# Stick-breaking values as high and low halves per head, projections on three banks, down products three behind

### What is the reference?

```python
h = rms_norm(x, norm_mix_g)                      # x: 1024 x 1024, float32
proj = h @ w_in                                  # q, k, v of two attentions, two gates
y_diff = differential_attention(...)             # 4 heads, two softmax maps each
# stick-breaking attention, 8 heads of 64:
z = jnp.einsum('bqhd,bkhd->bhqk', qb, kb) * scale
log_keep = jnp.where(causal, log_sigmoid(-z), 0.0)
after = cumsum(log_keep, axis=3, reverse=True) - log_keep
w = jnp.where(causal, jnp.exp(log_sigmoid(z) + after), 0.0)
y_sb = jnp.einsum('bhqk,bkhd->bqhd', w, v)
merged = gate_d * (y_diff @ w_branch_diff) + gate_s * (y_sb @ w_branch_sb)
x = x + merged @ w_out
up = rms_norm(x, norm_ffn_g) @ w_ffn_up          # 2 x 2816 wide
x = x + (gelu(causal_conv3(up[:, :F])) * up[:, F:]) @ w_ffn_down
out = rms_norm(x, norm_final_g)
```

### What was edited?

Values of the stick-breaking heads are kept as a float32r high half (ScalarE) and low half (VectorE), the two halves of one head side by side as 128 columns. The weights are written twice by ScalarE, rounded (`WX[..., 0, :]`) and in f32, and VectorE subtracts for their low half. A tile's product is two float32r matmuls, one per head, each of 128 x 128 value halves by the head's high and low weights (2 x 130 columns), into banks 7 and 3; all four cross products come out, and `y_of` adds three of them. The product stands ahead of the scores in a step. Bank 3 is thereby taken from the projections after the last but two stick-breaking keys, which go round three banks; the stick-breaking values are projected bank by bank over both weight halves, and a `diff_out` slot's two products share a bank. The down product runs three behind, and the last splits are placed between the last down products. `WX`, `YT` and the value tiles `VS` are new; waits and a smaller DMA scratch, which follow from this, are left out.

```diff
@@ -57,6 +57,7 @@
+DOWN_LAG = 3
@@ -104,9 +105,9 @@
-        if f >= 2:
-            one("down", f - 2)
-    s.extend([("down", f) for f in range(NF - 2, NF)])
+        if f >= DOWN_LAG:
+            one("down", f - DOWN_LAG)
+    s.extend([("down", f) for f in range(NF - DOWN_LAG, NF)])
@@ -229,6 +236,8 @@
+        WX = sbuf(three, "WX", [P, 3, 2, 2 * Q], f32r)
+        YT = sbuf(three, "YT", [P, 2, Q])
@@ -371,25 +379,27 @@
         groups, group_of = [], {}
-        turn = 0
+        turn, turns, sb_from = 0, 4, SLOTS.index(("K", "s", 2))
         for n, s in enumerate(SLOTS[:FIRST_OUT]):
+            if n == sb_from:
+                turn, turns = groups[-1][4] + 1, 3
             if s[0] == "K":
...
                     group_of[n, c] = len(groups)
-                    groups.append(("K", s[1], s[2], c, (turn + c) % 4))
+                    groups.append(("K", s[1], s[2], c, (turn + c) % turns))
                 turn += 2
...
                     group_of[n, b] = group_of[n - 1, b] = len(groups)
-                    groups.append(("V", s[1], s[2], b, (6, 7, 4, 5)[b] if s[1:3] == ("d", 0) else (turn + b) % 4))
+                    groups.append(("V", s[1], s[2], b, (6, 7, 4, 5)[b] if s[1:3] == ("d", 0) else (turn + b) % turns))
+                turn += 4
             elif s[0] == "diff_out":
-                for c in range(2):
-                    group_of[n, c] = len(groups)
-                    groups.append(("diff_out", None, 2 * s[1] + c, 0, (turn + c) % 4))
-                turn += 2
+                group_of[n, 0] = len(groups)
+                groups.append(("diff_out", None, s[1], 0, turn % turns))
+                turn += 1
             elif s[0] in ("Q", "gate"):
                 group_of[n, 0] = len(groups)
-                groups.append((s[0], s[1], s[-1], 0, turn % 4))
+                groups.append((s[0], s[1], s[-1], 0, turn % turns))
                 turn += 1
@@ -429,12 +439,16 @@
             in_reach = sum(1 for m in SPLIT if m < n + RAW_A)
-            his, los = split_to(min(done_or_begun + PAIRS - 1, in_reach, SPLIT.index(LAST_VALUE) + 1))
+            whole = SLOTS[n][:2] == ("V", "s")
+            held = whole and SLOTS[n][3]
+            his, los = split_to(min(done_or_begun + PAIRS - 1 - held, in_reach, SPLIT.index(LAST_VALUE) + 1))
             steps.extend(his)
...
                 los = []
-            parts = 4 if kind in "KV" and n > 1 else 1
+            parts = 8 * SLOTS[n][3] if whole else 4 if kind in "KV" and n > 1 else 1
+            if not parts:
+                steps.extend(los)
             for part in range(parts):
@@ -546,11 +560,12 @@
-            ahead = ("down", f - 1) if f else ("b", B_GROUP + 1)
+            spare = f + B_GROUP >= NF
+            ahead = ("down", f - DOWN_LAG + 1 + spare) if f + 1 >= DOWN_LAG else ("b", f + B_GROUP + 1)
...
-            steps += los[:1] + his[1:]
+            steps += los[:1] + his[1:2]
@@ -560,13 +575,15 @@
-            steps += los[1:]
-            if f >= 2:
+            steps += his[2:] + los[1:]
+            if f >= DOWN_LAG:
...
-        steps += [("gelu", NF - 1), ("product", NF - 1)] + his + los
-        for f in range(NF - 2, NF):
+        steps += [("gelu", NF - 1), ("product", NF - 1)]
+        for f in range(NF - DOWN_LAG, NF):
...
+            steps += his[:1] + los[:1]
+            his, los = his[1:], los[1:]
@@ -602,6 +619,13 @@
+        def value_his(u, k):
+            return VS[u][:, k, :, :].rearrange("p a (r s c) -> p (a r) s c", r=2, s=2)[:, :, 0, :]
+        def value_los(u, k):
+            return VS[u][:, k, :, :].rearrange("p a (r s c) -> p (a r) s c", r=2, s=2)[:, :, 1, :]
@@ -741,9 +765,11 @@
                             k = 2 * part + x
-                            last = act.activation(VB[i][:, k, :], PS[:, b, x * 256:(x + 1) * 256], ACT.Copy,
-                                                  scale=rr[:, 2, k:k + 1])
-                        last.then_inc(p_evv, 1)
+                            to, got = VB[i][:, k, :], PS[:, b, x * 256:(x + 1) * 256]
+                            if fam == "s":
+                                to, got = value_his(i, k), got.rearrange("p (h c) -> p h c", h=4)
+                            last = act.activation(to, got, ACT.Copy, scale=rr[:, 2, k:k + 1])
+                        last.then_inc(v_hi if fam == "s" else p_evv, 1)
                     elif kind == "Q":
@@ -814,15 +840,13 @@
                         act.wait_ge(b_ar, x + 1)
+                        act.activation(WX[:, x % 3, 0, :], WF[:, x % 3, :], ACT.Exp).then_inc(b_wh, 1)
+                        act.wait_ge(b_wh, x + 1)
                         act.activation(WF[:, x % 3, :], WF[:, x % 3, :], ACT.Exp).then_inc(b_we, 1)
...
                         act.activation(AB[:, x % 2, :], AB[:, x % 2, :], ACT.Ln, bias=1.0).then_inc(b_ln, 1)
-                def y_last():
-                    act.wait_ge(b_av, NT)
-                    act.activation(Y[0:64, NH + NPAIR - 1, :], PS[0:64, 7, 0:Q], ACT.Copy).then_inc(b_yl, 1)
 
@@ -973,6 +997,14 @@
                     if kind == "V":
+                        if fam == "s":
+                            dve.wait_ge(v_hi, 4 * i + part + 1)
+                            for x in range(2):
+                                k = 2 * part + x
+                                got = PS[:, b, x * 256:(x + 1) * 256].rearrange("p (h c) -> p h c", h=4)
+                                last = dve.scalar_tensor_tensor(value_los(i, k), got, rr[:, 2, k:k + 1],
+                                                                value_his(i, k).bitcast(f32), ALU.mult, ALU.subtract)
+                            last.then_inc(p_evv, 1)
                         return
@@ -1079,14 +1112,19 @@
+                def y_of(p):
+                    for r in range(2):
+                        b = (7, 3)[r]
+                        dve.tensor_reduce(YT[0:64, 0, :], PS[64:P, b, 0:2 * Q].rearrange("p (a q) -> p q a", a=2),
+                                          AX.X, ALU.add).then_inc(b_y1, 1)
+                        dve.wait_ge(b_y1, 2 * p + r + 1)
+                        dve.tensor_tensor(YT[0:64, 1, :], PS[0:64, b, Q:2 * Q], YT[0:64, 0, :], ALU.add).then_inc(b_y2, 1)
+                        dve.wait_ge(b_y2, 2 * p + r + 1)
+                        last = dve.tensor_tensor(Y[64 * r:64 * r + 64, NH + p, :], PS[0:64, b, 0:Q], YT[0:64, 1, :],
+                                                 ALU.add)
+                    last.then_inc(b_y, 1)
...
-                    if 0 <= s - 3 < NT and tiles[s - 3][1] == 0:
-                        p = tiles[s - 3][0]
-                        dve.wait_ge(b_av, s - 2)
-                        for r in range(2):
-                            last = dve.tensor_copy(Y[64 * r:64 * r + 64, NH + p, :],
-                                                   PS[64 * r:64 * r + 64, 7, r * Q:(r + 1) * Q])
-                        last.then_inc(b_y, 1)
@@ -1111,6 +1149,14 @@
+                    if 0 <= s - 1 < NT:
+                        x = s - 1
+                        dve.wait_ge(b_we, x + 1)
+                        dve.tensor_tensor(WX[:, x % 3, 1, :], WF[:, x % 3, :], WX[:, x % 3, 0, :].bitcast(f32),
+                                          ALU.subtract).then_inc(b_wl, 1)
+                    if 0 <= s - 2 < NT - 1 and tiles[s - 2][1] == 0:
+                        dve.wait_ge(b_av, s - 1)
+                        y_of(tiles[s - 2][0])
@@ -1126,7 +1172,7 @@
-                    dve.tensor_copy(Y[64:128, NH + NPAIR - 1, :], PS[64:128, 7, Q:2 * Q]).then_inc(b_yl, 1)
+                    y_of(NPAIR - 1)
@@ -1318,8 +1364,24 @@
                     if part == 0:
+                        if s[:2] == ("V", "s"):
+                            wait_weights(pe, n - 1)
                         wait_weights(pe, n)
-                    if kind == "K":
+                    if s[:2] == ("V", "s"):
+                        g = group_of[n, part // 2]
+                        if part % 2 == 0:
+                            wait_bank(pe, g)
+                        for kh in range(2):
+                            w = w_view(n - 1 + kh, 4)
+                            for k in range(4):
+                                for i, j in ((0, 0), (0, 1), (1, 0)):
+                                    last = pe.matmul(PS[:, groups[g][4], part % 2 * 256:(part % 2 + 1) * 256],
+                                                     HT[:, j, 4 * kh + k, part * P:(part + 1) * P], w[:, i, k, :],
+                                                     start=part % 2 == 0 and kh == 0 and k == 0 and i == j,
+                                                     stop=kh == 1 and k == 3 and i == 1, skip_group_check=True)
+                        if part % 2:
+                            last.then_inc(p_mm, 1)
+                    elif kind == "K":
                         c, kh = divmod(part, 2)
@@ -1357,13 +1419,14 @@
+                        g = group_of[n, 0]
+                        wait_bank(pe, g)
...
```

(74 more changed lines are left out.)

### What did one profiled run look like?

The page is one execution under the profiler, slowest core; times in us unless marked ns, Lnnn a source line. Parts: engine busy times, 40 slices in busy tenths (PEclk is TensorE's granted clock), DMA queues, the critical chain, the costliest instruction groups (busy, mean ns, idle before and its releaser), DMA issues.

```text
span 445.4 us, 7682 instructions; the slowest of 8 cores (444.8 to 446.5 us)
## 1 busy us (share of the span) xinstructions
PE 434.1 (97%) x2974; PEld 392.5 (88%) x2974; DVE 256.5 (58%) x568; ACT 208.3 (47%) x413; POOL 13.5 (3%) x26
## 2 busy tenths in 40 slices
PE   8999999999999999999999999999999999999992
PEld 7689987799977999887999999999999988888981
DVE  3695625664134440266764766742474887777773
ACT  5773423323324223337354553523286676676554
POOL 1014000100000010000000000000000000000001
PEclk9999999999999999999999999999999999999998
DMA  7993040241101100211220099997899999999501
GB/s 219 276 302 105 1 142 1 96 124 65 49 0 49 47 2 1 96 56 39 95 97 0 1 274 314 328 347 221 250 315 305 298 338 331 335 312 338 187 1 47
DMA packets 21475, 71.32 MB, mean 160 GB/s; under 512 B 2424, under 2 KB 3868, under 8 KB 21440
## 3 DMA queue, kind: packets, MB, share of 16 engines
q1 hardware_dynamic: 21152, 70.32, 49.2%
q10 hardware_dynamic: 288, 0.52, 0.6%
HBM read 70.31 MB, written 0.52 MB: 159 GB/s over the span
## 4 chain that ended last, share of the span: by engine, by line
PE 89%; DMA 4%; DVE 3%; ACT 2%; SPq 1%; issue 1%; DVEq 0%; ACTq 0%
PE PS L1349 20%; PE PS L1330 14%; PE PS L1374 10%; PE PS L1552 8%; PE PS L1572 7%; PE PS L1609 5%; PE PS L1531 3%; PE PS L1501 3%; DMA XT<-in_xt 3%; PE PS L1416 3%; PE PS L1303 2%; PE PS L1489 2%; PE PS L1472 2%; PE PS L1516 2%; PE PS L1447 2%; PE PS L1364 2%
## 5 line engine op out<-in xcount | busy, mean ns | idle before, releaser
L1349 PE MATMUL PS<-WA,HT 128*128 128x256 f32 x768 | 96.8, 284 | 0.0
L1349 PEld LDWEIGHTS PS<-WA,HT 128*128 128x128 f32 x768 | 93.0, 188 | 1.9 <-issue 1.2
L1330 PE MATMUL PS<-HT,WA 128*128 128x512 f32 x288 | 70.9, 398 | 0.0
L1330 PEld LDWEIGHTS PS<-HT,WA 128*128 128x128 f32 x288 | 53.1, 188 | 12.8 <-issue 0.7
L1552 PEld LDWEIGHTS PS<-H,RBW 128*128 128x128 f32 x288 | 34.9, 190 | 1.4
L1552 PE MATMUL PS<-H,RBW 128*128 128x130 f32 x288 | 35.2, 275 | 0.0
L690 ACT ACTIVATE WA<-RA 128x1024 fp32r<-128x1024 f32 x22 | 23.1, 1051 | 21.4 <-DMA RA<-in_weights 13.4
L919 DVE TENSOR_TENSOR WA<-RA,WA 128x1024 fp32r<-128x1024 f32 x22 | 26.8, 1219 | 9.8 <-ACT WA L690 9.6
L1374 PEld LDWEIGHTS PS<-HQ,RA 128*128 128x128 f32 x256 | 30.2, 190 | 0.5
L1374 PE MATMUL PS<-HQ,RA 128*128 128x130 f32 x256 | 30.6, 274 | 0.0
L1112 DVE TENSOR_TENSOR WF<-ZC,PS 128x260 f32<-128x260 f32 x32 | 13.6, 424 | 27.7 <-PE PS L1472 27.7
(11 more groups left out here) (169 smaller groups left out, 713.0 us busy)
## 6 DMA issues: line engine op xcount, KB each, us to landing
RBW<-in_weights SPq DMA_DIRECT2D x72, 512.0 KB, 10.0
RA<-in_weights SPq DMA_DIRECT2D x48, 512.0 KB, 7.1
XT<-in_xt SPq DMA_DIRECT2D x7, 512.0 KB, 12.4
RA<-in_weights SPq DMA_DIRECT2D x4, 256.0 KB, 7.5
XO<-in_xt SPq DMA_DIRECT2D x1, 520.0 KB, 14.6
BT<-in_rel_win SPq DMA_DIRECT2D x1, 512.0 KB
GF<-in_norm_final_g SPq DMA_DIRECT2D x1, 512.0 KB, 8.8
XT<-in_xt ACTq DMA_DIRECT2D x1, 256.0 KB, 5.0
```

Of the source, the lines that this page charges most:

```text
L1330: last = pe.matmul(bank(groups[g][4]), w[:, i, k, :], HT[:, j, k, c * 512:(c + 1) * 512], start=k == 0 and i == j, stop=k == KT - 1 and i ...
L1349: last = pe.matmul(PS[:, groups[g][4], x * 256:(x + 1) * 256], HT[:, j, 4 * kh + k, kt * P:(kt + 1) * P], w[:, i, k, :], start=kh == 0 and ...
```

### How long did it take before?

| | |
|---|---|
| time, median of 3 runs | 450.23 us (449.61 to 450.55) |
| the profiled execution's own time | 448.61 us |
| its span on its cores | 444.8 to 446.5 us |
| span of the core on the page | 445.4 us |
| PE busy / PEld busy | 434.1 us (97%) / 392.5 us |
| DVE / ACT / POOL busy | 256.5 us (58%) / 208.3 us / 13.5 us |
| granted TensorE clock, dies 0 and 1 | 0.993, 0.995 |
| weights-by-values products (L1501), first to last start | 205.7 to 304.0 us |

### What was predicted before the run?

The prediction took TensorE to bound the kernel where the change acts. It summed 450.2 - 7 (product) - 1.5 (third down product) + 2 (VectorE waits) to near 443.5 us, range 439.0 to 449.0.

### What happened to the run time?

New time over old: 0.9947, so faster.

The changed kernel takes 447.21 us (median of 7 runs) where the kernel before took 449.61 us (7 runs); the ratio is 0.9947, with a 95% interval of 0.9931 to 0.9963. That is 2.4 us less (1.7 to 3.1 by the interval), not 6.7. Two of the seven runs after, of 465.04 and 503.26 us, were slow, with some cores granted 0.81 to 0.93 of the clock, and the ratio leaves them out.

The account below looks back on a forecast made before the run.

Parts of the forecast that it names:

- TensorE is the bound, and the product gets cheaper: Stick-breaking stage: TensorE fully busy; two f32r matmuls per tile replace f32 passes, 6 to 8 us less, 7 taken.
- 0.60 us a tile: Old product of weights and values: 64 passes busy 19.2 us, so 0.60 us a tile, becoming 0.35 to 0.41.
- I give back 2 to 3 us: Stick-breaking stage: VectorE works in order, so TensorE will wait in a few steps; 2 to 3 us lost.
- up to 9.3 us of 10: VectorE's work in its fullest windows, before the stage gets shorter; second value block's low halves come on top.
- some 0.6 us more per 10 us: VectorE's three-step sums of the outputs, six short operations for two, add some 0.6 us per 10 us.
- using both halves of a value block at once would hide: Value projections: wanting both halves of a value block at once should hide behind the block before; no cost.
- The third down product: Kernel's end: it stands between last split and its use, covering most of TensorE's 2.2 us wait; 1.5 us less.
- VectorE as the pacer of every tile, the way to a slower kernel: Stick-breaking stage: about 3.5 us a tile instead of 3.2, 10 us longer, about 458 us; chance of slower 0.17.

### Why was the prediction wrong?

**The main cause: new waits of TensorE for VectorE took back 4.8 of the 6.2 us that the cheaper product saves in the stick-breaking stage.** From the first stick-breaking query product to the last product of weights and values the stage fell from 123.9 to 122.4 us only, while TensorE's waits in it grew from 0.3 to 5.1 us. With three pieces of VectorE's work taken away or moved at once (the output sums cut to copies, the weights' low halves left out, one split of weights moved behind the queries), and the same matmuls, the stage took 117.9 us with 0.6 us of waits, and the kernel stood at 0.9863 of the kernel before (0.9837 to 0.9888) instead of 0.9947.

**TensorE is the bound, and the product gets cheaper: right, and nearly in size.** The forecast took 6 to 8 us, and 7 in its sum. It came to 6.2 us: 32 times 438 less 244 ns. The forecast's 0.60 us a tile was a group's busy time by its count; that contains the overlap of the last pass with the next matmul, since passes recorded with 382 ns ended 219 ns apart. The Trainium skill, Perfetto Trace Analysis, section "Tensor Engine Instruction (MATMUL, LD_WEIGHTS)", says that the end reported for a matmul is an estimate from its size, not an observation; distances between like neighbours, as taken here, lean on it less. For the new matmuls the forecast used 176 to 203 ns from groups of three and two, where 122 ns is their distance. The error is in both terms and mostly cancels.

**"I give back 2 to 3 us", 2 of them in the sum: this step failed, for the new waits took 4.8 us.** The mechanism was named, VectorE working in order, but sized from its busy share, up to 9.3 us of 10. That share came as forecast and was not the limit: from 230 to 240 us VectorE was busy 9.30 us and TensorE did not wait once, and over 128 us of the stage VectorE was busy 96 us. What cost was what stood ahead of a needed operation in its queue, at places that the list of steps shows:
- The sums of a head pair's outputs are six operations in a row, 2.2 us. The forecast spread them over the window as some 0.6 us more per 10 us; they came as one run. They stood ahead of the second value block's last low halves and of the next pair's release of its banks. With copies in their place, the waits of 1.64 and 0.51 us went and the stage was 2.6 us shorter.
- Thirty-two subtractions for the weights' low halves, 13.5 us in all. Without them the stage was 1.8 us shorter and the waits 1.7 us less.
- One split of 1.06 us on ScalarE and 1.22 us on VectorE. The forecast said that using both halves of a value block at once would hide; it let no matmul of that block wait for weights to speak of, but it pushed this split in front of the first queries' scaling, and the first scores waited 1.04 us. With the split moved behind, that wait was gone and the stage 1.0 us shorter.

The three overlap: alone they shorten the stage by 2.6, 1.8 and 1.0 us, together by 4.5.

**The third down product: 1.5 us forecast, about 0.9 measured.** The time from the stage's end to the kernel's end fell from 142.2 to 141.3 us. With the lag of two put back it was 142.0 us, and the kernel stood at 0.9968 of the kernel before (0.9955 to 0.9981) instead of 0.9947. The forecast saw the wait of 2.2 us for VectorE's last low weights as a lack of TensorE work to cover it. The extra product of 1.4 us did go there, but the wait stayed, 2.1 us: the last down product starts when a chain of ScalarE and VectorE steps behind the last up product has run, and this grew. After, it ran from the up product's end at 430.61 us to 436.93, and before from 432.98 to 438.50, 6.3 us against 5.5. The last up products follow each other as before (on core 5 their ends lie 3.2, 3.2 and 3.4 us apart in both kernels), but VectorE falls behind them. The change puts one more split of weights into the first block without a part of b, so that two low halves (WL) stand there in VectorE's queue instead of one, and the second, 1.22 us, stands ahead of a step of the block's own chain (FP). From then on VectorE read each up product (FA) 0.83, 0.97 and 0.99 us after its end instead of 0.17, 0.29 and 0.19. That block, the last FA, and the end of the chain (WL, then the product), after and then before:

```profile
421.08 1.22 DVE L943 TENSOR_TENSOR WL<-RBW,WL 128x1024 fp32r<-128x1024 f32 x1
...
422.86 1.22 DVE L943 TENSOR_TENSOR WL<-RBW,WL 128x1024 fp32r<-128x1024 f32 x1
424.00 0.28 DVE L1236 TENSOR_TENSOR FP<-FC,PS 128x128 f32<-128x128 f32 x1
...
431.60 0.29 DVE L1217 TENSOR_TENSOR FA<-PS,RS 128x130 f32<-128x130 f32 x1
...
435.65 1.22 DVE L943 TENSOR_TENSOR WL<-RA,WL 128x1024 fp32r<-128x1024 f32 x1 [0.65 <-ACT WL L714]
...
436.93 1.91 PE L1675 MATMUL PS<-WL,GH 128*128 128x512 f32 x6 [2.11 <-DVE WL L943]
```
```profile
423.43 1.22 DVE L919 TENSOR_TENSOR WL<-RBW,WL 128x1024 fp32r<-128x1024 f32 x1
...
425.67 0.29 DVE L1190 TENSOR_TENSOR FP<-FC,PS 128x128 f32<-128x128 f32 x1 [0.38 <-ACT FC L857]
...
433.17 0.28 DVE L1171 TENSOR_TENSOR FA<-PS,RS 128x130 f32<-128x130 f32 x1
...
437.22 1.22 DVE L919 TENSOR_TENSOR WL<-RA,WL 128x1024 fp32r<-128x1024 f32 x1 [0.65 <-ACT WL L690]
...
438.50 1.93 PE L1609 MATMUL PS<-WL,GH 128*128 128x512 f32 x6 [2.19 <-DVE WL L919]
```

From FA on, the chain is as long as before (4.05 us to WL in both); FA started 1.0 us after the up product's end instead of 0.2. With the lag of two and the old places of the splits put back, that was 0.3 us. That the chain alone sets the end was not tested by shortening it, nor was the extra split moved by itself.

**The sum.** 6.2 less 4.8 in the stage and 0.9 behind it make 2.3 us; 2.4 were measured. The forecast's terms add up to 6.5 us. Of the 4.2 us between, 2.8 are the waits (2 forecast, 4.8 measured), 0.8 the product (7 and 6.2) and 0.6 the third down product (1.5 and 0.9). The measured 447.2 us lies inside the stated 439.0 to 449.0 us, but the gain is about a third of the forecast one. VectorE as the pacer of every tile, the way to a slower kernel, did not come: the waits were few and single.

### What carries over to other kernels?

When work moves from a full engine to one that works in order, do not size the loss by the second engine's busy share. Walk its queue at each place where the full engine waits for it and add up what newly stands ahead: runs of small dependent operations, splits that were pushed back a slot. Price a short group of matmuls by the distance between their ends, not by the group's busy time over its count.

### What did the runs show of the hardware?

A recorded f32 pass of 260 columns ended 219 ns after the one before, and a float32r matmul of the same 260 columns 119 to 122 ns, in a stretch with a granted clock of 1.00. Matmuls of 130 columns in f32 passes were 112 ns apart, 256 in float32r 118 ns and 512 in float32r 233 ns.

In the last down product, behind TensorE's wait of some 2.4 us, the granted clock fell on some cores and not on others. With the lag of two put back, core 5 had a granted clock of 0.54 from 434.5 to 437.5 us, where its 512-column matmuls were 426 to 427 ns apart (1.2 GHz, the lower of the two levels), and from the stage's end to its own end it took 143.1 us; the six cores whose matmuls stayed near 233 ns apart there took 142.0 to 142.1 us.
